# Gathered U rows: pair products on VectorE, sums on ScalarE, one-hot sums copied in runs of four

## The diff under test

The dots outside the one-hot rounds (36 in the first blocks, 144 in the dense rounds, 60 after the one-hot rounds) are replaced by pairs: VectorE multiplies two fetched rows with their tokens in one 128x2048 instruction into one of two product buffers, which lie in the space of `hot`; ScalarE sums each product in place by a copy with an accumulator, behind the store of a block. VectorE waits for the sums of the pair before last. The fetch order within six slots changes so that a pair has tokens of adjacent or of one tile. The 144 dots in the one-hot rounds stay as they were, but for that order. The one-hot sums are copied with source and destination walked in the other order, so that the destination is written in runs of four floats.

```diff
-DOTS_FIRST = (0, 0, 0, 0, 0, 0, 2, 6, 6, 6, 6, 6)
+PAIRS_FIRST = (0, 0, 0, 0, 0, 0, 1, 3, 3, 3, 4, 4)
 DOTS_BATCH = (2, 1, 2, 1)
-DOTS_STEP = (3, 3, 3, 3, 3, 3, 3, 3)
+PAIRS_STEP = (1, 2, 1, 2, 1, 2, 1, 2)
+PAIRS_REST = (2, 2, 2, 2, 2, 2, 2, 2, 2, 2, 2, 2, 2, 2, 1, 1)
+IN_CYCLE = (0, 1, 3, 4, 2, 5)
...
+        pair = [P.h[:, GT + 2 * x:GT + 2 * x + 2] for x in range(RING // 2)]
+        plain_of = (plain[:, 0:2], plain[:, 0:2], plain[:, 2:3].broadcast_to([128, 2, D]))
+        def place(n):
+            return n // RING * RING + IN_CYCLE[n % RING]
+        product_of = hot[:].rearrange("p c x q n t -> p (c x q n t)").bitcast(F32).rearrange(
+            "p (u x d) -> p u x d", u=2, d=D)
+        def number_of(j):
+            return j if 2 * j < SINGLE.start else j - len(SINGLE) // 2
+        def wait_read(e, n):
+            if n in SINGLE:
+                e.wait_ge(ga.dotted, n - SINGLE.start + 1)
+            else:
+                e.wait_ge(multiplied, number_of(n // 2) + 1)
...
-                for m in range(PICKS):
-                    if m >= RING:
-                        e.wait_ge(ga.dotted, m - RING + 1)
-                    ga.fetch(nc, P.a["peer_u"][0], m, ring[m % RING], fetched[m % RING])
+                for n in range(PICKS):
+                    if n >= RING:
+                        wait_read(e, n - RING)
+                    ga.fetch(nc, P.a["peer_u"][0], place(n), ring[n % RING], fetched[n % RING])
...
-                    dst = wt[:, v, :, q * QUAD:(q + 1) * QUAD].rearrange("p j t -> p t j")
-                    nc.scalar.activation(dst, pw[:, q % 2], ACT.Copy, scale=1.0 / G_SCALE).then_inc(w_ready, 1)
-                def quad(q, after_hi=lambda r: None):
+                    nc.scalar.activation(wt[:, v, :, q * QUAD:(q + 1) * QUAD],
+                                         pw[:, q % 2].rearrange("p t j -> p j t"), ACT.Copy,
+                                         scale=1.0 / G_SCALE).then_inc(w_ready, 1)
+                def sum_pair(j, number, dst):
+                    e.wait_ge(multiplied, number + 1)
+                    for x in range(2):
+                        at = place(2 * j + x)
+                        product = product_of[:, number_of(j) % 2, x]
+                        nc.scalar.activation(product, product, ACT.Copy,
+                                             accum_out=dst[:, at:at + 1]).then_inc(reduced, 1)
...
+                def sum_step(i, r):
+                    start, count = sum(PAIRS_STEP[:r]), PAIRS_STEP[r]
+                    if r == 0:
+                        e.wait_ge(ga.dots_ready, i + 1)
+                    for j in range(start, start + count):
+                        sum_pair(j, i * sum(PAIRS_STEP) + (DOTS_F // 2 + j), acc_pairs)
+                def keep_sums(i):
+                    e.wait_ge(reduced, i * PER_A + (DOTS_F + PER_A))
+                    nc.scalar.activation(ga.dots[:, bass.ds(i * PER_A + DOTS_F, PER_A)], acc_pairs[:],
+                                         ACT.Copy).then_inc(ga.dots_ready, 1)
...
                         for n in range(ND_N):
                             gelu(*at_block(q, r + 1), n)
                         store(*at_block(q, r + 1))
+                        after_store(r)
...
+                def sum_first(b):
+                    for j in range(sum(PAIRS_FIRST[:b]), sum(PAIRS_FIRST[:b + 1])):
+                        sum_pair(j, j, ga.dots)
...
+                def sum_rest(b):
+                    before = sum(PAIRS_REST[:b])
+                    for j in range(before, before + PAIRS_REST[b]):
+                        sum_pair(SINGLE.stop // 2 + j, SINGLE.start // 2 + j, ga.dots)
...
-                def dot(m, r, before, dst):
+                def dot(m, before, dst):
+                    r = m % RING
                     e.wait_ge(fetched[r], before * 16 + 16)
-                    v_.tensor_tensor_reduce(out=ring[r], in0=ring[r], in1=plain[:, m % GT], scale=1.0, scalar=0.0,
-                                            op0=ALU.mult, op1=ALU.add, accum_out=dst).then_inc(ga.dotted, 1)
+                    v_.tensor_tensor_reduce(out=ring[r], in0=ring[r], in1=plain[:, place(m) % GT], scale=1.0,
+                                            scalar=0.0, op0=ALU.mult, op1=ALU.add,
+                                            accum_out=dst).then_inc(ga.dotted, 1)
+                def multiply(j, before, number):
+                    x = j % (RING // 2)
+                    for r in (2 * x, 2 * x + 1):
+                        e.wait_ge(fetched[r], before * 16 + 16)
+                    if not isinstance(number, int) or number >= 2:
+                        e.wait_ge(reduced, number * 2 - 2)
+                    v_.tensor_tensor(product_of[:, number_of(j) % 2], pair[x], plain_of[x], ALU.mult
+                                     ).then_inc(multiplied, 1)
...
-                    for m in range(sum(DOTS_FIRST[:j]), sum(DOTS_FIRST[:j + 1])):
-                        dot(m, m % RING, m // RING, ga.dots[:, m:m + 1])
+                    for m in range(sum(PAIRS_FIRST[:j]), sum(PAIRS_FIRST[:j + 1])):
+                        multiply(m, 2 * m // RING, m)
...
                     for r in range(4 * Q_DENSE):
                         turn(*at_block(i * Q_DENSE + GT, r + 2))
                         if r in steps:
                             steps[r]()
-                        start = dots(i, PER_A, DOTS_F, start, DOTS_STEP[r])
+                        for j in range(sum(PAIRS_STEP[:r]), sum(PAIRS_STEP[:r + 1])):
+                            multiply(DOTS_F // 2 + j, i * (PER_A // RING) + (DOTS_F + 2 * j) // RING,
+                                     i * (PER_A // 2) + (DOTS_F // 2 + j))
                         lo(*at_block(i * Q_DENSE + GT, r + 2))
...
+                    keep_dots(i)
+                e.wait_ge(w_summed, NSUB * NB * 2 + 4)
+                def rest_pairs(b):
+                    before = SINGLE.stop // 2 + sum(PAIRS_REST[:b])
+                    for j in range(before, before + PAIRS_REST[b]):
+                        multiply(j, 2 * j // RING, number_of(j))
...
-                        split(*at_block(q, r + 2), some_dots)
+                        split(*at_block(q, r + 2), lambda: rest_pairs(4 * (q - W0 - Q_W) + r))
```

More of the change, by code:

```diff
@@ L1626, in experts @@
         cur = sb("cur", [128, 2, NB, 4, BATCH], F16)
-        acc = sb("acc", [128, max(2 * DOTS_SUB, sum(DOTS_STEP))])
+        acc = sb("acc", [128, 2 * DOTS_SUB])
+        acc_pairs = sb("acc_pairs", [128, 2 * sum(PAIRS_STEP)])
         wt = region[:, 0:2 * NK * SUB].rearrange("p (u j t) -> p u j t", u=2, t=SUB)
@@ L1640, in experts @@
             s, ("made", "self", "shifted", "exped", "rows", "rows_t", "picks_hi", "picks_done"))
-        cur_ready, onehot, scaled, w_summed, w_ready = map(
-            s, ("cur", "onehot", "scaled", "w_summed", "w"))
+        cur_ready, onehot, scaled, w_summed, w_ready, multiplied, reduced = map(
+            s, ("cur", "onehot", "scaled", "w_summed", "w", "multiplied", "reduced"))
         Q_DENSE = 2
@@ L1648, in experts @@
         Q_REST = TAIL - W0 - Q_W
-        PER_A, PER_W = sum(DOTS_STEP), 2 * DOTS_SUB
+        PER_A, PER_W = 2 * sum(PAIRS_STEP), 2 * DOTS_SUB
         DOTS_A, DOTS_W = ND * PER_A, NSUB * DOTS_SUB
[L1651 to L1654, removed]
+        DOTS_F = 2 * sum(PAIRS_FIRST)
+        SINGLE = range(DOTS_F + DOTS_A, DOTS_F + DOTS_A + DOTS_W)
+        assert SINGLE.stop + 2 * sum(PAIRS_REST) == PICKS and sum(DOTS_BATCH) == DOTS_SUB
+        assert len(PAIRS_FIRST) == 4 * GT and len(PAIRS_STEP) == 4 * Q_DENSE and len(PAIRS_REST) == 4 * Q_REST
+        assert DOTS_F % RING == 0 and PER_A % RING == 0 and PER_W % RING == 0 and len(IN_CYCLE) == RING
+        pair = [P.h[:, GT + 2 * x:GT + 2 * x + 2] for x in range(RING // 2)]
[11 more added lines that the diff above has]
+                e.wait_ge(multiplied, number_of(n // 2) + 1)
         def at_block(q, r):
@@ L1717, in _ @@
                     e.wait_ge(stored[u], (NK // 2 + 1) * 16)
-                e.wait_ge(ga.dotted, PICKS)
+                wait_read(e, SINGLE.stop - 1)
+                wait_read(e, PICKS - 1)
                 e.wait_ge(ga.h_out, 16)
@@ L1752, in weights, with quad @@
                     e.wait_ge(w_summed, (i * 2 + v) * (2 * NB) + q + 1 + 4)
-                    dst = wt[:, v, :, q * QUAD:(q + 1) * QUAD].rearrange("p j t -> p t j")
-                    nc.scalar.activation(dst, pw[:, q % 2], ACT.Copy, scale=1.0 / G_SCALE).then_inc(w_ready, 1)
-                def quad(q, after_hi=lambda r: None):
+                    nc.scalar.activation(wt[:, v, :, q * QUAD:(q + 1) * QUAD],
[18 more added lines that the diff above has]
+                                         ACT.Copy).then_inc(ga.dots_ready, 1)
+                def quad(q, after_hi=lambda r: None, after_store=lambda r: None):
                     for r in range(4):
@@ L1778, in _ @@
                 store(0, 0)
+                def sum_first(b):
```

(48 more changed lines are left out.)

## The program it belongs to

```python
eidx = jnp.take_along_axis(cidx, ci, axis=-1)
g = jax.nn.softmax(cs, axis=-1)
u = U[eidx]
act = jax.nn.gelu(jnp.einsum('thkd,td->thk', u, xb).astype(jnp.float32))
wgt = (g * act).astype(xb.dtype)
return jnp.einsum('thk,thkd->td', wgt, V[eidx])
```

## The kernel as it stood

| | |
|---|---|
| median of 3 runs | 3260.48 us (3259.72 to 3262.16) |
| profiled execution | 3260.75 us, span 3259.0 us |
| busy over the span | PE 3114.5, DVE 2664.6, ACT 1094.7, POOL 1076.0 us |
| 1040 to 1120 us (dense rounds) | PE 77.49, DVE 78.20, ACT 22.28 of 80 us |
| 1500 to 1600 us (one-hot rounds) | PE 96.71, DVE 96.96, ACT 57.14 of 100 us |
| dots (L1957) | 384, mean 1216 ns; idle before them 31.4 us, 31.3 of it for the fetch |
| copies of one-hot sums (L1754) | 192, mean 1166 ns |
| low halves (L1822) | idle before them 12.6 us for ScalarE's high half |
| granted TensorE clock | 0.985 over the span |

### Its profile

The page is one execution under the profiler, slowest core; times in us unless marked ns, Lnnn a source line. Parts: engine busy times, 40 slices in busy tenths (PEclk is TensorE's granted clock), DMA queues, the critical chain, the costliest instruction groups (busy, mean ns, idle before and its releaser), DMA issues. The chain is left out here.

```text
span 3259.0 us, 50760 instructions
## 1 busy us (share of the span) xinstructions
PE 3114.5 (96%) x17340; PEld 2833.0 (87%) x17340; DVE 2664.6 (82%) x4848; ACT 1094.7 (34%) x1462; POOL 1076.0 (33%) x840
## 2 busy tenths in 40 slices
PE   7999998996989999999999999799999999999998
PEld 7999977996989999999999999688888888888877
DVE  5444543898989999999999986699999999999954
ACT  5545532111322222355555522222222222222242
POOL 1111110110255445444444463333343343333300
PEclk9999998998999999999999999899999999999999
DMA  3211141111699999999999998899999999999911
GB/s 119 62 56 49 47 145 39 44 37 39 221 319 287 286 288 289 295 320 328 328 323 321 328 351 304 330 370 344 362 347 361 345 357 351 357 351 359 336 47 59
DMA packets 405709, 806.62 MB, mean 248 GB/s; under 512 B 36192, under 2 KB 260080, under 8 KB 398192
## 3 DMA queue, kind: packets, MB, share of 16 engines
q0 software_dynamic: 110592, 402.70, 36.2%
q1 hardware_dynamic: 273136, 302.08, 28.2%
q10 hardware_dynamic: 21888, 100.67, 7.8%
HBM read 690.84 MB, written 114.50 MB: 247 GB/s over the span
## 5 line engine op out<-in xcount | busy, mean ns | idle before, releaser
L1501 POOL DMA_INDIRECT h<-in_peer_u,ga_rows x384 | 557.1, 1451 | 642.5 <-DVE ea_acc L1957 467.9
L157 PE MATMUL ea_pa<-x_rest_hi,ea_uhi 128*128 128x384 f32 x2048 | 698.4, 341 | 55.2 <-DVE ea_ulo L1822 53.0
L159 PE MATMUL ea_pa<-x_rest_hi,ea_ulo 128*128 128x384 f32 x2048 | 687.8, 336 | 0.0
L158 PE MATMUL ea_pa<-x_rest_lo,ea_uhi 128*128 128x384 f32 x2048 | 687.0, 335 | 0.0
L1501 POOL DMA_INDIRECT eo_ring<-in_peer_v,ga_rows x384 | 406.4, 1058 | 683.2 <-DVE h L2267 626.1
L2267 DVE SCALAR_TENSOR_TENSOR h<-eo_ring,eo_share,h 128x1024 f32<-128x1024 f32 x384 | 490.1, 1277 | 0.0
L1957 DVE CUSTOM_DVE_ANT_0 h<-h,x_plain 128x1024 f32<-128x1024 f32 x384 | 454.2, 1216 | 31.4 <-DMA h<-in_peer_u,ga_rows 31.3
L157 PEld LDWEIGHTS ea_pa<-x_rest_hi,ea_uhi 128*128 128x128 f32 x2048 | 386.7, 189 | 63.0 <-DVE ea_ulo L1822 29.0
L158 PEld LDWEIGHTS ea_pa<-x_rest_lo,ea_uhi 128*128 128x128 f32 x2048 | 387.1, 189 | 0.0
L159 PEld LDWEIGHTS ea_pa<-x_rest_hi,ea_ulo 128*128 128x128 f32 x2048 | 386.3, 189 | 0.0
L2192 ACT ACTIVATE eo_phi<-eo_prod 128x512 fp32r<-128x512 f32 x192 | 121.7, 634 | 787.4 <-DVE eo_prod L2241 722.6
(11 more groups left out here) (361 smaller groups left out, 5780.7 us busy)
## 6 DMA issues: line engine op xcount, KB each, us to landing
ea_raw<-in_peer_u SPq DMA_DIRECT2D x512, 128.0 KB, 6.4
x_region<-in_peer_v SPq DMA_DIRECT2D x128, 512.0 KB, 10.5
act_scratch<-ea_stage ACTq DMA_DIRECT2D x128, 384.0 KB, 5.9
w_scratch<-x_region ACTq DMA_DIRECT2D x24, 2048.0 KB, 9.6
x_region<-w_scratch SPq DMA_DIRECT2D x16, 1536.0 KB, 11.4
x_region<-act_scratch SPq DMA_DIRECT2D x16, 1536.0 KB, 16.0
eo_wt<-w_scratch SPq DMA_DIRECT2D x16, 1536.0 KB, 10.6
eo_at<-act_scratch SPq DMA_DIRECT2D x16, 1536.0 KB, 14.7
```

Of the source, the lines that this page charges most:

```text
L157: nc.tensor.matmul(out, w[0], x[0], start=first, stop=False)
L158: nc.tensor.matmul(out, w[0], x[1], start=False, stop=False)
L159: return nc.tensor.matmul(out, w[1], x[0], start=False, stop=last)
L1501: nc.gpsimd.indirect_dma_start(out=dst, out_offset=None, in_=table, in_offset=bass.IndirectOffsetOnAxis(ap=self.rows[:, m % GT, m // GT:m ...
```

## A guess before measuring

TensorE and VectorE were taken as nearly full in the dense steps, VectorE in the one-hot part. 3260 + 25 (first blocks) + 4 (dense) + 5 (after one-hots) - 4 (copy) = 3290 us, 8 in 10 between 3258 and 3312; slower 0.82.

## Timing with the edit

New time over old: 1.0256, so slower.

The changed kernel takes 3343.26 us against 3260.1 us, 83 us more: a ratio of 1.0256, 95% interval 1.0243 to 1.0269. All of the loss lies in `experts`, where the change acts.

The account below looks back on a forecast made before the run.

Parts of the forecast that it names:

- this loop: Two product buffers: a step's third pair waits until ScalarE, after a GELU, sums the first; VectorE's next low half waits behind it.
- The price of the multiply and of the sum: 2,048-column multiply about 2.3 us, some 0.1 us less per pair; ScalarE gains about 1.07 us per row.
- The loop in the first blocks: Blocks with three or four pairs take 14.5 or 16.6 us: 21 us lost, some 4 for sums behind the last.
- TensorE's stand: Per three-pair block: GELU 0.5, sums 2.1, multiply 2.3, low half 1.2, about 6.1 us; a four-pair block 2.1 more.
- The dense rounds: High half waits behind two to four sums: 0.7 us lost per round, 4 in all.
- The blocks after the one-hots: Two pairs per block come to about 8.5 to 9 us against 8.4: 5 us lost.
- The one-hot copy: In the one-hot part, the shorter copy helps VectorE's waits by perhaps 4 us.

## Review

### Why the prediction was right in direction and wrong in size

The main cause is the place of the sums. ScalarE takes them behind the GELU of the block that TensorE has just ended, so VectorE's next multiply, its low half and TensorE's next block wait for them in turn. With nothing changed but the sums put ahead of the GELUs, the kernel took 3289.4 us instead of 3343.3: 54 of the 83 us. A second cause is the pair as a unit: with each wide multiply also split into two single-row ones, each of which waits for its own row and frees its own slot, it took 3269.2 us, 20 less again. The last 9 us were not taken apart. The schedule is part of them: the kernel before with its single dots, but as many rows per block as the change takes, took 3271.8 us, 11 more than without. The sums agree better than the stages, though: the one-hot rounds with their entry still took 3.7 us more than before with single-row multiplies, and only 0.2 more with the schedule alone. The shares were taken off in this order; in another order they may come out otherwise.

The step of the prediction that failed is where it let this loop act. It charged VectorE's wait for a sum only to a third or fourth pair in a block, and priced the blocks with one or two pairs, in the dense rounds and after the one-hot rounds, at 4 and 5 us. A pair needs the sums of the pair two before it, so those blocks wait too: there the change cost 25.3 and 24.4 us, and putting the sums ahead of the GELUs gave back 18.2 and 20.5 of them. In the last blocks the wait as such was the cost: with the sums left behind the GELUs, but nobody waiting for them, they took 145.5 us instead of 166.7. In the dense rounds that did not help (437.6 instead of 439.1), as ScalarE's high halves stood behind the sums too; how the 18.2 us divide between the two stays open.

- **The price of the multiply and of the sum: right.** Forecast were some 2.3 us per pair and 1.07 us per row; the wide multiply measured 2281 ns, and sums start 1.04 us after one another. The Trainium skill, "VectorE: DVE Perf Modes", section "The perf-mode tier table", lists 2293 ns for a tensor_tensor of 2,048 fp32 elements in SBUF; the trace agrees. So two products in one instruction save VectorE almost nothing against two dots at 1216 ns each.
- **The loop in the first blocks: the mechanism was right, its size was not.** Forecast were 14.5 us for a block with three pairs and 16.6 for one with four, 21 us lost in five blocks and 4 behind them; measured were 15.5 us for the first block with three pairs, 17.4 to 17.6 for the next two and 19.4 to 19.9 for those with four, 33 us in all for the five; the two blocks behind them took 18.1 us instead of 16.9. Two terms were short. TensorE's stand, put at 6.1 us, was 6.89 us, as the store's issue and the waits between engines were left out. And the block behind a stand was taken at its usual 8.4 us; it took 10.5 us (914.82 to 925.29), as TensorE ran at half rate, a granted clock of 0.50, for 4 us, after 6 us without a matmul in which the granted clock came to 0.79 on average. The Trainium skill, "TensorE: Matmul & The Clock Gate", section "What's actually happening", states that the throttled clock is the default state and activity releases it; these rows agree, with 0.50 in the 4 us behind a stand of 6.89 us and 0.99 in the 6.4 us after those.
- **The dense rounds: the step that failed most.** Forecast were 0.7 us per round, 4 in all, since "the high half waits behind two to four sums"; measured were 25.3 us, 4.2 per round. The loop was not counted there: VectorE waited 27.2 us for sums in these rounds, and 6.3 us for high halves, against 4.0 before. With the sums ahead of the GELUs the dense rounds took 420.9 us instead of 439.1. Left behind the GELUs but with nobody waiting for them, they still took 437.6, with VectorE waiting 17.4 us for high halves and 13.5 us for fetches: to cut the one wait did not help while the others stood. The step that stands out most is not where most of the 18.2 us lie. In a middle round the sixth of eight steps, with two pairs behind a one-pair step, took 9.9 us instead of 5.8, and VectorE stood 3.03 us for a sum in it; with the sums ahead it still took 9.2, with 2.28 us of waiting for rows. Over the six rounds these sixth steps give back 5.8 us and the other steps 12.4, of them 5.4 in the last round. What stays in the sixth steps is the pair and the schedule: they took 35.0 us in all before, 57.1 with the sums ahead, 47.0 with single-row multiplies as well, and 46.0 with single dots in the same schedule.
- **The blocks after the one-hots: the loop left out.** Forecast were 8.5 to 9 us per block, 5 us in all; measured were 24.4 us, with most blocks at about 11 us and the others near 8.2. Here the two pairs of a block need the sums of both pairs of the block before, and VectorE waited 20.8 us for sums. With the sums ahead this stage took 146.2 us, against 142.3 before and 166.7 with the change.
- **The one-hot copy: forecast -4 us, measured nothing.** It went from 1166 to 596 ns, but put alone into the kernel before it gave a ratio of 0.9995 (0.9986 to 1.0005). Those rounds are VectorE's, busy 494 of 510 us. What the prediction left out was their entry: the one-hots lie in the products' space, and VectorE waited 7.3 us there until ScalarE had summed the last pairs and copied the sums; that stage took 6.0 us more. With the sums ahead of the GELUs it still waited 6.4 us, and with each sum cut to one value 6.8: that points to the copy, which stayed behind the last GELU and store.
- **Fetching in pairs: not in the sum at all.** A pair starts when its later row is there and frees both slots at its end. With each row taken singly the kernel was 20 us faster (ScalarE's sums could then also start row by row; that share is not separated), and it is seen only once the wait for the sums is gone: with the change VectorE waits 23.0 us for fetches, with the sums ahead of the GELUs 56.9 us, with single-row multiplies 34.6 us.

### What to carry to other kernels

Before work is moved to an idle engine, see what stands in front of it in that engine's queue: ScalarE had been busy only 22.28 of 80 us in the dense rounds before, but its queue was parked at a GELU for TensorE, and the sums put behind that GELU came too late; ahead of it they gave back 54 us. Put such work ahead of the instruction that waits, and count the buffers between the engines for the fullest and for the shortest step, not for the average. With few slots in a ring, keep the unit that waits and frees as small as the unit that is fetched; two at once must save more than the wait for the second one.

### What the runs showed of the hardware

A stand of 6.89 us put TensorE's granted clock to 0.50 for the 4 us that followed (12 matmuls, then 37 in 6.4 us), so it cost about 2.1 us on top, 10.5 against 8.4 us for the block. The copy out of PSUM with the same 512 values took 1166 ns when the destination was written one float at a time and 596 ns when it was written in runs of four, with the stride then on the reading side. The Trainium skill, "SBUF — State Buffer", section "Door 1: The DMA port swizzle", speaks of 16-byte lines, that is four floats, within which accesses run at full bandwidth and between which each crossing pays; both durations point that way, though the order of reading changed with that of writing, and no run parts the two. ScalarE's copy of 1,024 floats with an accumulator took no longer than the rounding copy of the same width without one, 1049 against 1055 ns, and the accumulator's read of 185 ns lies under the next instruction, which starts 1.04 us after the last.
